# Decoder layer on eight cores: the conditioning vector loaded on the weights' queue, the last layer's end by token halves, and two orders of work changed

## The diff under test

The small load of c is issued by SyncE as the first transfer of the weights' queue, and no longer by ScalarE. The products of the decays that need only the logs come first, and a second count of lf_done releases the last product alone. The sum of squares of the second norm takes its first two tiles earlier in UP 0. The loads of the earlier tokens' rows share two semaphores. In the last piece of DOWN the products of k 6 and 7 are done for tokens 0 to 65 and then for tokens 66 to 131, those of the second half into other banks; residual, squares, sums, the norm and the store of y follow by these halves, with Ln and Exp in place of Sqrt and the reciprocal. The diff, with most unchanged lines left out:

```diff
@@ -42,6 +42,7 @@
+ENDS = (slice(0, N // 2), slice(N // 2, N))
@@ -367,6 +368,7 @@
+    Y = HFX[:].rearrange("p k n -> p (k n)")[:, 0:KT * N].rearrange("p (e k n) -> p e k n", e=2, k=KT)
@@ -378,9 +380,8 @@
-    xp_in = [S(f"xp_in{j}") for j in range(NPRI)]
-    xt_in = [S(f"xt_in{p}") for p in range(5)]
-    wk_in = [S(f"wk_in{p}") for p in range(5)]
+    xt_in = [None] + [S(f"xt_in{p}") for p in range(1, 5)]
+    wk_in = [None] + [S(f"wk_in{p}") for p in range(1, 5)]
@@ -462,11 +463,13 @@
+    end_ps = PS[:, 4:6, 0:N]
@@ the sync engine's block @@
+            sp.dma_start(CC[:], c_d).then_inc(S("c_in"), 16)
             sp.dma_start(PR[:, LEAD + PACK2:LEAD + PACKN + KT * P], ada0_d).then_inc(S("ada0_in"), 16)
@@ -477,7 +480,7 @@
-                        sp.dma_start(XP[:, j, :], x_prior_d[j]).then_inc(xp_in[j], 16)
+                        sp.dma_start(XP[:, j, :], x_prior_d[j]).then_inc(S("xp_in" if j < DVE_ROWS else "xp_rest_in"), 16)
@@ -498,7 +501,7 @@
-                sp.dma_start(y_d[:, 4 * half:4 * half + 4, :], HF2[:, 4 * half:4 * half + 4, :]).then_inc(S("y_out"), 16)
+                sp.dma_start(y_d[half], Y[:, half]).then_inc(S("y_out"), 16)
@@ -733,11 +736,12 @@
                 pe.wait_ge(S("lf_done"), 1)
+                mm(SM[:, B7_AT:B7_AT + H], TRI, LF[:, 7, :], start=True, stop=True)
+                mm(SM[:, BL_AT:BL_AT + H], ONES, LF[:, 7, :], start=True, stop=True)
                 mm(SM[:, D_AT:D_AT + 32].rearrange("p (a b) -> p a b", a=2), ONES, CP[:, 0:2, 16:32], start=True, stop=False)
                 mm(SM[:, D_AT:D_AT + 28], STRI, LF[:, 0:7, :].rearrange("p t h -> p (t h)"), start=False, stop=False)
-                mm(SM[:, D_AT + H:D_AT + 32], ONES, LFC[:].rearrange("p t h -> p (t h)"), start=False, stop=True)
-                mm(SM[:, B7_AT:B7_AT + H], TRI, LF[:, 7, :], start=True, stop=True)
-                mm(SM[:, BL_AT:BL_AT + H], ONES, LF[:, 7, :], start=True, stop=True).then_inc(S("decay_sums"), 1)
+                pe.wait_ge(S("lf_done"), 2)
+                mm(SM[:, D_AT + H:D_AT + 32], ONES, LFC[:].rearrange("p t h -> p (t h)"), start=False, stop=True).then_inc(S("decay_sums"), 1)
@@ -856,19 +860,53 @@
-            def sums(_):
-                for k in (0, 1, 6, 7):
+            def sums(tiles):
+                for k in tiles:
-                        pe.wait_ge(S("sq2_sum"), 4 if _ else 2)
-                    elif _ and k >= 6:
-                        pe.wait_ge(S("sq2_last"), k - 5)
+                        pe.wait_ge(S("sq2_sum"), 2)
+                if 7 in tiles:
+                    ins.then_inc(S("ss2_mm"), 1)
+            def sums_end(e):
+                for k in (0, 6, 7):
+                    if k == 0:
+                        pe.wait_ge(S("sq2_sum"), 5)
+                    elif k == 6:
+                        pe.wait_ge(S("sq2_last"), e + 1)
+                    elif k == 7 and e:
+                        pe.wait_ge(S("sq2_last"), 3)
+                    ins = mm(PS[:, 6 + e, ENDS[e]], ONES, SQ2[:, k, ENDS[e]], start=k == 0, stop=k == KT - 1)
+            def down_end():
+                slot, landed = raw_at(("lin", "DOWN", 15))
+                pe.wait_ge(raw_in[slot], landed)
+                out = out_ps("DOWN", 15)
+                for t in range(2):
+                    for k in range(KT - 2):
+                        mm(out[:, t], weights("DOWN", 15, t, k), U[:, 3 * KT + k], start=False, stop=False)
+                for e, cols in enumerate(ENDS):
+                    for t in range(2):
+                        for k in (KT - 2, KT - 1):
+                            ins = mm(out[:, t, cols] if e == 0 else end_ps[:, t, cols], weights("DOWN", 15, t, k), U[:, 3 * KT + k, cols], start=e == 1 and k == KT - 2, stop=k == KT - 1)
+                        if (e, t) != (1, 1):
+                            ins.then_inc(S("half_mm"), 1)
+                ins.then_inc(S("out_mm"), 1)
+            def final(_):
+                sums_end(0)
+                sums_end(1)
+                if (kind, i) == ("DOWN", 15):
+                    down_end()
+                    return
@@ -903,8 +941,10 @@
                     for k in range(KT):
-                        if t == 1 and (kind, i, k) == ("UP", 0, 4):
-                            sums(0)
+                        if (kind, i, t, k) == ("UP", 0, 0, KT - 2):
+                            sums((0, 1))
+                        if (kind, i, t, k) == ("UP", 0, 1, 4):
+                            sums((6, 7))
                         if t == 0 and (kind, i) == ("K", 0):
@@ -918,13 +958,11 @@
                         ins = mm(out[:, t], weights(kind, i, t, k), x(k), start=first and k == 0, stop=last and k == KT - 1)
-                    if t == 0 and (kind, i) == ("DOWN", 15):
-                        ins.then_inc(S("half_mm"), 1)
                 ins.then_inc(S("out_mm" if last else "down_mm"), 1)
                       scoremm=scores, C=C, turn=turn_own, num=num, hturn=hturn, state=state, sturn=sturn, semb=semb, sstate=sstate,
-                      final=lambda _: sums(1), lin=lin)
+                      final=final, lin=lin)
             for name, *at in EVENTS:
@@ -934,7 +972,6 @@
-            act.dma_start(CC[:], c_d).then_inc(S("c_in"), 16)
@@ -1008,7 +1045,7 @@
-                act.wait_ge(xp_in[j], 16)
+                act.wait_ge(S("xp_in"), 16 * DVE_ROWS)
@@ -1140,19 +1177,15 @@
-                if (kind, i) == ("DOWN", 3):
-                    for t in range(2):
-                        act.wait_ge(*((S("res_half"), 1) if t == 0 else evicted("DOWN", 15)))
-                        f(SQ2[:, 6 + t], X2[:, 6 + t], ACT.Square).then_inc(S("sq2_last"), 1)
-                    return
-            def rstd(n):
-                act.wait_ge(S("ss2_mm"), n)
-                f(RS2[:], k_ps[:, 0:N], ACT.Sqrt, bias=EPSC[:, 0:1], scale=1.0 / D).then_inc(S("std2"), 1)
+            def rstd_end(e):
+                act.wait_ge(S("ss2_mm"), 2 + e)
+                own.link(f(RS2[:, ENDS[e]], PS[:, 6 + e, ENDS[e]], ACT.Ln, bias=EPSC[:, 0:1], scale=1.0 / D))
+                f(RS2[:, ENDS[e]], RS2[:, ENDS[e]], ACT.Exp, scale=-0.5).then_inc(S("rs2_done"), 1)
@@ -1160,7 +1193,8 @@
-                rstd(1)
+                act.wait_ge(S("ss2_mm"), 1)
+                f(RS2[:], k_ps[:, 0:N], ACT.Sqrt, bias=EPSC[:, 0:1], scale=1.0 / D).then_inc(S("std2"), 1)
@@ -1174,9 +1208,14 @@
-                square("DOWN", 3)
-                scaled(3)
-                rstd(2)
+                act.wait_ge(S("res_half"), 1)
+                f(SQ2[:, 6:8, ENDS[0]], X2[:, 6:8, ENDS[0]], ACT.Square).then_inc(S("sq2_last"), 1)
+                act.wait_ge(S("res_half"), 2)
+                f(SQ2[:, 6, ENDS[1]], X2[:, 6, ENDS[1]], ACT.Square).then_inc(S("sq2_last"), 1)
+                act.wait_ge(*evicted("DOWN", 15))
+                f(SQ2[:, 7, ENDS[1]], X2[:, 7, ENDS[1]], ACT.Square).then_inc(S("sq2_last"), 1)
+                rstd_end(0)
+                rstd_end(1)
@@ -1192,6 +1231,8 @@
+                if (kind, i) == ("DOWN", 0):
+                    f(JT[:], EPSC[:], ACT.Ln)
@@ -1309,8 +1350,8 @@
+                dve.wait_ge(S("xp_rest_in"), 16 * (NPRI - DVE_ROWS))
-                    dve.wait_ge(xp_in[j], 16)
@@ -1355,7 +1396,8 @@
-                own.link(tt(LF, LF, NVALID.rearrange("p (t h) -> p t h", h=H), ALU.mult))
+                tt(LF, LF, NVALID.rearrange("p (t h) -> p t h", h=H), ALU.mult).then_inc(S("lf_done"), 1)
+                dve.wait_ge(S("lf_done"), 1)
                 own.link(tt(LF2[:, 4:11], LFZ[:, 4:11], LFZ[:, 3:10], ALU.add))
@@ -1536,21 +1578,18 @@
-            def residual(y, i, m, halves=range(2)):
-                for t in halves:
+            def residual(y, i, m):
+                for t in range(2):
-            def rstd(n):
-                dve.wait_ge(S("std2"), n)
+            def rms2(_):
+                dve.wait_ge(S("std2"), 1)
-                dve.wait_ge(S("rs2_done"), n)
-            def rms2(_):
-                rstd(1)
+                dve.wait_ge(S("rs2_done"), 1)
@@ -1562,11 +1601,24 @@
-                rstd(2)
-                for half in range(2):
-                    part = slice(4 * half, 4 * half + 4)
-                    dve.wait_ge(S("xg_done"), 4 * half + 4)
-                    tt(HF2[:, part], HF2[:, part], rep(RS2[:], 4), ALU.mult).then_inc(S("y_done"), 1)
+                dve.wait_ge(S("xg_done"), 6)
+                dve.wait_ge(S("xg_end"), 2)
+                for e in range(2):
+                    dve.wait_ge(S("rs2_done"), 2 + e)
+                    tt(Y[:, e], HF2[:, :, ENDS[e]], rep(RS2[:, ENDS[e]], KT), ALU.mult).then_inc(S("y_done"), 1)
+            def residual_end(ps, e, t):
+                for a, b, q in ((e * (N // 2), L, 0), (L, N, 1)):
+                    x = X2[:, 6 + t, a:b]
+                    ins = stt(x, ps[:, t, a:b], MOD[:, GT2 + 6 + t, q:q + 1], x, ALU.mult, ALU.add)
+                return ins
+            def scaled_end(e):
+                for t in range(2):
```

(25 more changed lines are left out.)

## What the kernel has to compute

```python
mod = (silu(c) @ w_ada + b_ada)[:, None, :]
sh1, sc1, gt1, sh2, sc2, gt2 = split(mod, 6, axis=-1)
h = rmsnorm(x, g1n) * (1 + sc1) + sh1
mix, new_conv, C1, n1, m1 = mixer(h, conv_prev, C0, n0, m0, ...)   # gated conv + mLSTM
#   inside: logf = log_sigmoid(softcap(fg)); b = cumsum(logf)      # the "decays"
x = x + gt1 * mix
h = rmsnorm(x, g2n) * (1 + sc2) + sh2
x = x + gt2 * (square(relu(h @ w_up)) @ w_down)
y = rmsnorm(x, g_final)                                           # y: (tokens, 1024)
```

## Baseline

| what | us |
|---|---|
| three timed runs | 406.99, 428.8, 431.41 |
| the profiled execution, its own time | 405.24 |
| its span on the slowest core | 403.7 |
| TensorE busy | 388.7 (96% of the span) |
| VectorE, ScalarE, GpSimd busy | 206.3, 111.8, 36.9 |
| weights' queue, share of 16 DMA engines | 81.3% |
| TensorE's waits for weights of UP and DOWN, the three longest | 0.9, 0.8, 0.7 |
| granted TensorE clock, all cores | 0.987 to 0.998 of full speed |

### Its profile

How to read it: one execution, slowest core, us unless ns; L and a number is a source line. 1 busy time by engine, 2 the same in 40 slices (tenths; PEclk the granted TensorE clock), 3 DMA queues, 4 the chain that set the end, 5 groups by cost and what they waited for, 6 DMA issues and landing times.

```text
span 403.7 us, 7925 instructions; the slowest of 8 cores (398.1 to 403.7 us)
## 1 busy us (share of the span) xinstructions
PE 388.7 (96%) x3006; PEld 357.7 (89%) x3006; DVE 206.3 (51%) x486; ACT 111.8 (28%) x265; POOL 36.9 (9%) x48
## 2 busy tenths in 40 slices
PE   5999999999999999999999999999999999999993
PEld 4777776899899988999998999999999999989992
DVE  0435605595577898559805675654511118335103
ACT  1334507584834320031114424102211110101001
POOL 1000000000000000029940003030000000000000
PEclk9899999999999999999999999999999999999997
DMA  6999999999631793867997589899999999999921
GB/s 180 318 320 310 339 332 326 328 326 330 213 112 58 275 299 113 287 238 229 323 319 265 209 240 313 296 292 181 270 340 342 305 315 335 340 331 339 347 109 55
DMA packets 17942, 109.01 MB, mean 270 GB/s; under 512 B 2144, under 2 KB 3184, under 8 KB 6384
## 3 DMA queue, kind: packets, MB, share of 16 engines
q1 hardware_dynamic: 17024, 106.36, 81.3%
q0 software_dynamic: 736, 2.13, 1.7%
q10 hardware_dynamic: 144, 0.01, 0.0%
HBM read 106.89 MB, written 1.61 MB: 269 GB/s over the span
## 4 chain that ended last, share of the span: by engine, by line
PE 80%; DMA 14%; DVE 2%; ACT 1%; issue 1%; SPq 1%; DVEq 0%; ACTq 0%
PE PS L920 48%; DMA PR<-w_up 7%; DMA PR<-w_down 5%; PE PS L793 3%; PE PS L682 3%; PE PS L757 3%; PE PS L759 3%; PE PS L758 3%; PE PS L688 3%; PE PS L685 3%; PE PS L642 2%; DMA CC<-c 2%; PE PS L673 1%; PE PS L604 1%; PE PS L702 1%
## 5 line engine op out<-in xcount | busy, mean ns | idle before, releaser
L920 PEld LDWEIGHTS PS<-HF,PR 128*128 128x128 f32 x992 | 114.0, 189 | 1.9 <-issue 1.3
L920 PE MATMUL PS<-HF,PR 128*128 128x132 f32 (+1 forms) x992 | 114.9, 276 | 0.7 <-DMA PR<-w_up 0.7
L1271 DVE SCALAR_TENSOR_TENSOR JUNK<-RAW,SILU 128x1024 f32<-128x1024 f32 x36 | 49.7, 1381 | 2.9 <-DVE JUNK L1271 0.3
L920 PE MATMUL PS<-HF,RAW 128*128 128x132 f32 (+1 forms) x384 | 45.0, 276 | 0.0
L920 PEld LDWEIGHTS PS<-HF,RAW 128*128 128x128 f32 x384 | 44.3, 189 | 0.7 <-issue 0.4
L920 PE MATMUL PS<-U,PR 128*128 128x132 f32 x320 | 36.8, 276 | 0.9 <-DMA PR<-w_down 0.8
L920 PEld LDWEIGHTS PS<-U,PR 128*128 128x128 f32 x320 | 36.3, 190 | 1.3 <-issue 1.3
L1271 DVE SCALAR_TENSOR_TENSOR JUNK<-PR,SILU 128x1024 f32<-128x1024 f32 x28 | 35.3, 1260 | 2.6 <-DVE JUNK L1271 0.3
L1544 DVE SCALAR_TENSOR_TENSOR X<-PS,MOD,X 128x128 f32<-128x128 f32 (+1 forms) x32 | 7.0, 280 | 41.1 <-PE PS L920 41.1
L1583 DVE TENSOR_TENSOR U<-TMP 128x264 f32<-128x264 f32 x13 | 5.6, 434 | 39.0 <-ACT TMP L1189 39.0
L1053 ACT ACTIVATE XPH<-XP,RSX 128x128 fp32r<-128x128 f32 x56 | 17.2, 389 | 24.5 <-PE PS L759 24.3
(11 more groups left out here) (329 smaller groups left out, 493.2 us busy)
## 6 DMA issues: line engine op xcount, KB each, us to landing
PR<-w_up SPq DMA_DIRECT2D x10, 1024.0 KB, 21.8
PR<-w_down SPq DMA_DIRECT2D x10, 1024.0 KB, 18.4
RAW<-w_ada_rows SPq DMA_DIRECT2D x9, 1024.0 KB, 9.3
PR<-w_ada SPq DMA_DIRECT2D x7, 1024.0 KB, 18.5
PR<-w_ada_rows SPq DMA_DIRECT2D x7, 1024.0 KB, 13.0
RAW<-w_up SPq DMA_DIRECT2D x6, 1024.0 KB, 20.6
RAW<-w_down SPq DMA_DIRECT2D x6, 1024.0 KB, 19.0
PR<-w_ga SPq DMA_DIRECT2D x4, 1024.0 KB, 8.8
```

Source lines behind the costliest of these rows:

```text
L920: ins = mm(out[:, t], weights(kind, i, t, k), x(k), start=first and k == 0, stop=last and k == KT - 1)
L1271: ins = stt(JUNK[:], raw_rows(slot)[:, t], 0.5, SILU[:, q], ALU.mult, ALU.mult, accum_out=MOD[:, m, q:q + 1])
```

## Timing with the edit

Change in run time: +5.6%.

The changed kernel took 430.81 us (median of 6, from 428.78 to 450.79), the kernel before 407.78 us (median of 6 beside it, from 405.69 to 431.41). The ratio is 1.056, with a 95% interval from 1.048 to 1.064: slower by over 5%.

A forecast was written before the change was run, and what follows sets the result against it. TensorE was taken to bound the kernel, busy 388.7 of 403.7 us. Start 0, decays 0.1 us gained and an unchanged end, counted from the lowest time before, 406.99, gave 406.6 us, range 404.3 to 409.0.

The forecast's parts named there:

- c moves nothing at the start: Start: c may land earlier, but the first tokens' cast ends at about 11.0 us, where the key weights' cast begins: 0.
- The strongest way to slower: UP and DOWN: delayed weights make TensorE wait 0.5 us more at 18 slots, about 416 us; slower by over 2%: 0.05.
- The decays gain 0.1 us: Decays: products fill TensorE's 0.52 us wait, but the next needs QF, ready at 79.6 us; gain 0.1 us.
- The end stays where it is: Last piece of DOWN and tail: four more products add 0.46 us; VectorE's last product still ends at 400.4 us.

## Looking back

### Why the prediction was wrong

**The main cause of the slowdown.** The forecast was 406.6 us, from 404.3 to 409.0, with no change of weight; the kernel took 430.81 us. The cores go by pairs here: 0 and 1, 2 and 3, 4 and 5, 6 and 7. A pair has fallen when the mean granted clock of its two cores over an execution is below 0.95. With c as the first transfer of SyncE's queue, both cores of a pair get it within 1 us of each other instead of 2 to 3 us apart, and in two of four traced pairs the two cores came to run the same stage within half a microsecond of each other. Such a pair is mostly granted 0.81 of TensorE's clock, from some moment between 78 and 96 us on, for about 160 us, and its cores end 24 to 31 us later. The slowest core sets the time: 430.81 us against 407.78. That this load is the edit that does it is shown: on one chip, with it alone put back the changed kernel took 402.86 us against 403.55 for the kernel before, and with it alone moved the kernel before took 426.37. There, over executions times pairs, the clock fell 13 times in 160 with the load on ScalarE's queue and 14 times in 36 with it first; 10 of 40 executions had a fallen pair, against 7 of 9. Without a fall there is no loss, as far as two executions show: those with the load first in which no pair fell took 402.08 and 403.92 us. Why the load does it is less sure. That the distance of the two cores is the link is argued from traces: in six executions with a fall, 12 of the 14 pairs that stood at most 1.1 us apart fell and none of the 6 at 1.2 to 4.2 us. With c late but the pairs nearer together again 18 of 24 fell, against 5 of 44 in the kernel before on that chip, but that run also had 18 more products at the start. No run changed the distance alone, and with the odd cores held back so that the pairs stood 5 to 8 us apart 12 of 24 pairs fell all the same.

**c moves nothing at the start (the sum's term was 0).** This is the step that failed: the term stood for one core, and it left out what the load does to the second core of a pair and to the clock. It was worked out from the timeline of the slowest core, and there it held nearly: the product that waits for QF began at 79.2 us instead of 79.7. But that core was the late one of its pair. Its neighbour had c at 5.65 us instead of 8.21 and was 2.1 us ahead at that product. The prediction set the first tokens back by about 0.4 us, behind the load; on the four early cores their cast began 1.1 to 1.9 us later, and these cores came to the product 0.8 to 2.9 us later (core 0 at 80.5 us instead of 77.6). The late cores moved by -1.3 to +0.1 us, and the distance shrank from 2.1 to 3.2 us to 0.0 to 1.3. What that term of 0 stood for measured 23 us.

**The strongest way to slower: TensorE waits for weights, 416 us.** It didn't come. On core 3 the waits for w_down are 3.1 us in all, on core 1 none stands among the longest. What grew on core 3 was the time of each product (from 402 to 446 ns in the mean for those of KHI and XPH). The granted clock stood among the figures before (0.987 to 0.998 in the profiled execution), and two of the three times before were 428.8 and 431.41, far from 406.99. In the later executions of the kernel before, every time from 425.9 to 432.5 us has a fallen pair. I counted from the lowest time and gave the chance of a fall no price. This was the rival that was missing, and the numbers to name it stood in the table.

**The decays gain 0.1 us, as QF comes next.** Its mechanism held: the products moved into the wait of 0.52 us, and TensorE then waited 0.63 us for QF. The 0.1 us itself is below what the times can tell. With the old order of the decays put back the clock still fell (6 of 16 pairs), so they aren't needed for the loss.

**The end stays where it is, give or take half a microsecond.** The sum held, its terms didn't, so that it came out is in part luck. The four more products cost more than I counted: a float32 product is two records here, so they are eight records, 0.9 us and not 0.46 (the last piece ran from 387.59 to 392.19 us, 4.6 us, where 32 full records took 3.7). A half-width record took as long as a full one (1.90 / 16 and 2.86 / 24, both 0.12 us). Against that, VectorE begins the residual at 390.96 us, 1.2 us ahead of the last product and not behind it, so that the tail is 3.34 us and not 4.72. The two leave 0.5 us; with the end and the smaller edits alone the ratio to the kernel before was 0.9996, interval 0.9985 to 1.0007.

**What stays open.** Whether the distance is the cause or goes along with it, as said above; that c's place on SyncE's queue works by another way isn't ruled out. Why pairs fell in 12 of 24 cases on one chip with their cores 5 to 8 us apart in the trace: on that chip the pairs of the kernel before fell in 13 of 44 too, and no trace shows how far apart they stood there. Distances are known only for the traced execution of each kernel, not for every timed one. The moments of the falls are measured; their reason isn't known.

The Trainium skill, page "TensorE: Matmul & The Clock Gate", Part 1, tells of a peak-current limit that takes the whole die to 13/16 of the clock and advises to expect 1.95 GHz of kernels on all cores. The traces agree on the level (0.81) and disagree on the reach: in the changed kernel cores 2 and 3 were at 0.81 while cores 0 and 1 of the same die stayed at 1.00, and in 28 of the 48 later executions of the kernel before all eight cores kept a mean clock of 0.98 or more of the 2.4 GHz.

### What to carry to other kernels

On all eight cores, read every core's clock and the same landmark on both cores of each pair before and after a change; a small load at the start can set how far apart they run, and here moving it cost far more than the rest of the change could save. Where some times before lie 5% above the rest, price that case in the prediction and ask what the change does to its chance. And judge a gain of 1 us from executions in which no core lost its clock: the end by halves, the decays and the smaller edits together were worth 0.2% (ratio 0.9977, interval 0.9957 to 0.9997), hidden under a loss of 5.6%.

### What the runs showed of the hardware that I had not expected

- The granted clock falls by pairs of neighbouring cores, both within 0.4 us, to 0.81, and comes back after 158 to 161 us although TensorE is busy throughout. It can fall again: with 6 us of copies on all cores, cores 0 and 1 fell at 88 us, rose at 247, and were at 0.81 again from about 300 us to the end, at 459.5 and 458.0 us.
- In every fallen pair that was traced the first fall came at 78 to 96 us, though TensorE had been busy since 12 us or so (since 17 to 25 us in the kernels with copies). In the changed kernel it came at 78 and at 84 us, just ahead of and within the run of 128 product records that began at about 80 us.
- Chips seem to differ. In the kernel before the pairs fell in 5 of 76 on one chip, 3 of 28 and 5 of 44 on two others, and 13 of 44 on a fourth, where nine of the falls were cores 2 and 3.
- In the kernel before, a load of 64 bytes to each partition took 6.5 to 7.1 us on ScalarE's queue on one core of each pair, and 4.4 or 4.5 us on the other, while SyncE's large transfers were under way; as the first of SyncE's in the changed kernel it took 1.6 to 2.5 us.
- With a branch on the core's number ScalarE sat idle for 3.5 us and loaded its table twice, 1.28 us each, on core 1, which ran the copies, and for 5.5 us with one table load on core 0, which didn't. Without the branch it sat idle for 1.2 and 2.5 us there, for the tokens, and loaded no table. So the branch cost about as much as the 3 us of copies that it guarded.
